# The causal mask on the diagonal: a matmul into the scores in place of a minimum over the exponentials

## What was changed

For each diagonal step the score matmul of each of the two key tiles is followed by a second matmul, identity times cm, that accumulates into the 128 columns on the diagonal. cm now holds -3e38 above the diagonal and 0 elsewhere. VectorE's minimum with cm, and the signal p_own behind it, are gone; the values' matmul of a diagonal step waits for the exponentials, or for the block mask where the step has one.

```diff
         for j in range(2):
             ...
             mm = e.matmul(pair[g % 2][:, j, c:512], lhsT=kT[s][:, kt * 128:(kt + 1) * 128],
                           rhs=qT[s][:, t * 512 + c:(t + 1) * 512], start=True, stop=True)
+            if n >= 2 * t:
+
+                if g == 0 and j == 0:
+                    e.wait_ge(masks_set.sem, masks_set.at["cm"])
+                mm = e.matmul(pair[g % 2][:, j, c:c + 128], lhsT=ident[:, :], rhs=cm[:, :], start=False, stop=True, skip_group_check=True)
         mm.then_inc(score_mm.sem, 1)
 ...
         if masked_cols(t, n):
             e.wait_ge(p_sel.sem, p_sel.at[h, i])
-        elif n >= 2 * t:
-            e.wait_ge(p_own.sem, p_own.at[h, i])
         else:
             e.wait_ge(p_exp.sem, p_exp.at[h, i])
 ...
-        e.tensor_scalar(out=cm[:, :], in0=kf[:, 0:128], scalar1=0.0, scalar2=BIG,
-                        op0=ALU.is_ge, op1=ALU.mult).then_inc(masks_set.sem, 1)
+        e.tensor_scalar(out=cm[:, :], in0=kf[:, 0:128], scalar1=0.0, scalar2=-BIG,
+                        op0=ALU.is_lt, op1=ALU.mult).then_inc(masks_set.sem, 1)
 ...
-        if n >= 2 * t:
-
-            own = bass.AP(tensor=p, offset=(n - 2 * t) * 256, ap=[[1024, 128], [512 + 128, 2], [1, 128]])
-            e.wait_ge(p_exp.sem, p_exp.at[h, i])
-            e.tensor_tensor(out=own, in0=own, in1=cm[:, :].unsqueeze(1).to_broadcast([128, 2, 128]), op=ALU.min).then_inc(p_own.sem, 1)
```

More of the change, by code:

```diff
@@ L509, in build_nc @@
     score_mm, p_exp, pv_mm = sig("score_mm", ST), sig("p_exp", ST), sig("pv_mm", ST)
-    p_own = sig("p_own", [(h, i) for h, i in ST if STEPS[i][1] >= 2 * STEPS[i][0]])
     p_sel = sig("p_sel", [(h, i) for h, i in ST if masked_cols(*STEPS[i])])
```

## The computation

```python
gate = einsum('bhsd,bhnd->bhsn', q, k_mean)          # past blocks only
_, sel = lax.top_k(gate, 3)
s_own = einsum('bhqd,bhkd->bhqk', qc, k_own) * scale
s_own = where(kpos[None, :] <= qpos[:, None], s_own, NEG_INF)
s_sel = where(validc, einsum('bhqd,bhqrkd->bhqrk', qc, k_sel) * scale, NEG_INF)
p = softmax(concatenate([s_sel, s_own], -1))
out = p_sel @ v_sel + p_own @ v_own
```

## The kernel as it stood

| what | value |
|---|---|
| time, median of 3 runs (lowest to highest) | 1761.97 us (1761.16 to 1762.71) |
| time of the profiled execution | 1762.4 us |
| its span on the slowest core (all cores) | 1760.9 us (1755.4 to 1760.9) |
| busy: TensorE / VectorE / ScalarE / GpSimd | 1667.9 / 1257.8 / 996.2 / 181.5 us |
| chain that ended last: TensorE / VectorE / issue / ScalarE | 86 / 6 / 3 / 2 % |

### Its profile

One profiled execution on the slowest core, in us unless ns is written; L12 is line 12 of the kernel. 1 busy time (PEld: TensorE's weight loads), 2 busy tenths in 40 slices (PEclk: granted clock), 3 DMA queues, 4 the chain that ended last, 5 costly groups with the idle time before them and its releaser, 6 DMA issues.

```text
span 1760.9 us, 30056 instructions; the slowest of 8 cores (1755.4 to 1760.9 us)
## 1 busy us (share of the span) xinstructions
PE 1667.9 (95%) x9464; PEld 830.0 (47%) x9648; DVE 1257.8 (71%) x2048; ACT 996.2 (57%) x1719; POOL 181.5 (10%) x233
## 2 busy tenths in 40 slices
PE   5999999999999999999989989998899999999996
PEld 1454445444444444444456653666444444444442
DVE  4466526539996279973888876887799972699826
ACT  3742284228884068852356651666689850688623
POOL 0011101100000000000132320232000000000000
PEclk9999999999999999999999999999999999999998
DMA  8646554732212322243022233133022212222305
GB/s 217 110 61 87 100 90 61 112 57 34 40 29 34 47 42 37 33 87 55 1 52 53 53 59 70 32 69 68 3 49 38 40 26 49 48 37 33 52 7 191
DMA packets 45545, 103.99 MB, mean 59 GB/s; under 512 B 3728, under 2 KB 16016, under 8 KB 44752
## 3 DMA queue, kind: packets, MB, share of 16 engines
q0 software_dynamic: 23040, 68.17, 26.4%
q1 hardware_dynamic: 22352, 33.90, 6.6%
HBM read 159.59 MB, written 10.62 MB: 97 GB/s over the span
## 4 chain that ended last, share of the span: by engine, by line
PE 86%; DVE 6%; issue 3%; ACT 2%; DMA 2%; DVEq 0%; ACTq 0%; POOL 0%; SPq 0%; POOLq 0%
PE pb L736 17%; PE pair L736 17%; PE pair L756 10%; PE pb L756 7%; PE pair L661 6%; PE pb L812 5%; PE pair L696 5%; PE pair L647 4%; PE pb L858 3%; PE pb L922 2%; PE pair L898 2%; PE pb L647 2%; PE pb L696 2%; PE pb L614 2%; DVE pT L1371 1%
## 5 line engine op out<-in xcount | busy, mean ns | idle before, releaser
L736 PE MATMUL pair<-yT,wslot 128*128 128x512 bf16 x1380 | 309.8, 379 | 1.5
L736 PE MATMUL pb<-yT,wslot 128*128 128x512 bf16 x1380 | 309.3, 379 | 1.5
L1282 DVE SCALAR_TENSOR_TENSOR tu<-au,cst,tu 128x512 f32<-128x512 f32 x352 | 263.8, 749 | 16.7 <-ACT tu L1040 4.2
L1282 DVE SCALAR_TENSOR_TENSOR tg<-ag,cst,tg 128x512 f32<-128x512 f32 x352 | 263.1, 748 | 5.3 <-ACT tg L1040 4.9
L1085 ACT ACTIVATE pT<-pair 128x1024 bf16<-128x1024 f32 (+1 forms) x160 | 148.9, 936 | 122.9 <-PE pair L898 120.0
L736 PEld LDWEIGHTS pb<-yT,wslot 128*128 128x128 bf16 x1408 | 137.8, 98 | 166.1
L736 PEld LDWEIGHTS pair<-yT,wslot 128*128 128x128 bf16 x1408 | 137.7, 98 | 166.1
L1456 POOL DMA_DIRECT2D wslot<-wts x148 | 83.3, 564 | 1232.5 <-PE pb L736 617.9
L956 ACT ACTIVATE sqb<-hT 128x512 bf16<-128x512 f32 x132 | 77.6, 622 | 205.0 <-DVE hT L1290 86.6
L1035 ACT ACTIVATE ag<-pair 128x512 f32<-128x512 f32 x88 | 52.6, 597 | 149.8 <-PE pair L736 149.3
L812 PE MATMUL pb<-yT,wslot 128*128 128x512 bf16 x504 | 126.8, 383 | 10.6 <-DVE r L1327 9.0
(11 more groups left out here) (140 smaller groups left out, 2366.6 us busy)
## 6 DMA issues: line engine op xcount, KB each, us to landing
wslot<-wts POOLq DMA_DIRECT2D x84, 512.0 KB, 5.9
wslot<-wts POOLq DMA_DIRECT2D x40, 256.0 KB, 4.3
wslot<-wts POOLq DMA_DIRECT2D x24, 352.0 KB, 4.6
hT<-xT SPq DMA_DIRECT2D x8, 1024.0 KB, 10.0
mrep<-maskrows SPq DMA_DIRECT2D x16, 384.0 KB, 6.8
outT<-hT SPq DMA_DIRECT2D x3, 2048.0 KB, 6.9
mrep<-maskrows SPq DMA_DIRECT2D x8, 512.0 KB, 4.3
wxd<-wts POOLq DMA_DIRECT2D x8, 352.0 KB, 9.4
```

The costliest lines, as they stand in the source:

```text
L736: mm = e.matmul(pb[bank], lhsT=wu[:, k, b, :], rhs=yT[:, k, ts(tt)], start=k == 0, stop=k == 7)
L1282: e.scalar_tensor_tensor(out=t[:, i, :], in0=a[:, lo:lo + 512], scalar=cw(l, chunk, k), in1=t[:, i, :], op0=ALU.mult, op1=ALU.add).then_in ...
```

## On the chip

The edit hardly moved the run time (+0.23%).

| | before | after |
|---|---|---|
| time, median of 11 runs each | 1761.36 us (1759.82 to 1762.71) | 1765.32 us (1763.86 to 1767.67) |
| ratio, 95% interval | | 1.0023 (1.0015 to 1.0031) |
| profiled execution, its span | 1762.4, 1760.9 us | 1765.51, 1764.0 us |

The account below looks back on a forecast made before the run. The prediction took TensorE to bound most of the attention stage, but not all. Plus 9.5 us for mask matmuls, minus 11 for deleted minima, gave about 1.5 us less: 1760.5 us, range 1752 to 1769.

Parts of the forecast that it names:

- That TensorE bounds the stage, and that the added matmuls lie on its path: Attention stage: TensorE, busy 342.5 of 379 us, bounds most of it; 8.3 to 11.3 us of matmuls nearly all on path.
- The price of a mask matmul, 65 to 88 ns: Diagonal steps: 128 added TensorE matmuls, priced from value projection (65 ns) and identity turn (88 ns), cost 8.3 to 11.3 us.
- That no wait would come between a score and the mask that is added to it: Diagonal steps on TensorE: mask matmul accumulates back to back on the score's columns, as value projection does, without extra wait.
- The relief, 10 to 11 us for 32.1 us of minima taken off VectorE: TensorE's waits on VectorE: 6 us back on nm, 3 to 4 on the block mask, 1 on the rest.
- That the diagonal minimum's time ahead of the gates is TensorE's time: Ahead of the gates, once a head: VectorE is behind, so the 1.36 us minimum beside GpSimd's rotary sum delays TensorE.
- The other side that was named: Waits on nm and block mask hang on rotary products and stay; plus 11 minus 3, 1770 us; slower overall given 0.32.

## Looking back

### Why the prediction was wrong: VectorE's time was not TensorE's

The prediction added 9.5 us for the mask matmuls, took 11 us off for the deleted minima, and came to 1.5 us less. The kernel became 4.0 us slower (1.0023, 1.0015 to 1.0031): 1765.32 us lies inside the range of 1752 to 1769 that was given, but the change went the other way. The main cause is TensorE's own added work: with the mask matmuls added to the kernel before and nothing taken away it takes 6.7 us more (1.0038), and what the change takes off VectorE gives back 1.6 us (with the mask matmuls left out of the changed kernel the time is 0.9991 of before, 0.9981 to 1.0000).

- **That TensorE bounds the stage, and that the added matmuls lie on its path:** right. In the attention stage TensorE was busy 345.6 of 380 us before and 351.1 after, on a core with complete records, and the added matmuls showed in the time.
- **The price of a mask matmul, 65 to 88 ns:** too high. 128 of them measured 6.7 us (4.4 to 8.8) where 9.5 was put into the sum, 52 ns each, and in the trace the next matmul starts 55 to 57 ns behind all but two of them. The prices were the busy time of two groups divided by their counts, which counts a modelled end in each run of matmuls that lies under the next ones; by their starts the same matmuls, of the value projection and of the turn through the identity, are 56 and 55 ns apart. The Trainium skill, "TensorE: Matmul & The Clock Gate", section "Back-to-back issue gap", gives about 81 ns for a stream of weight loads and matmuls of 128 columns and about 56 for one alone. The trace agrees with the second, also where such pairs stream (the value projection), and not with the first; by the first, 128 would have been 10.4 us (an estimate).
- **That no wait would come between a score and the mask that is added to it:** right. A mask matmul starts 215 ns (median) behind the score matmul of 512 columns that it adds to, and with the mask matmuls left out the next matmul starts 215 ns behind it too.
- **The relief, 10 to 11 us for 32.1 us of minima taken off VectorE:** the step that failed. It was 1.6 us, and 3.3 at most. I had taken 6 of the 8.6 us that TensorE waits for the gate mask; 2.6 came back, and 0.9 of these only because added matmuls run where TensorE had waited (with the mask matmuls added and the minima kept the wait is 7.7 us, with the minima gone and no mask matmuls 6.9). I had taken 3 to 4 of the 12.2 us that it waits for the block-mask minimum; 1.1 came back between the slowest cores of the two traces.
- **That the diagonal minimum's time ahead of the gates is TensorE's time:** wrong, and it is the core of the error. The minimum took 1.36 us there and 0.28 at its median. The difference was GpSimd's rotary sum of 1.52 us, and whichever operation with both inputs in SBUF VectorE started next during that sum lasted until 0.08 to 0.28 us behind its end: the diagonal minimum before (1.36 us), the block-mask minimum once that was deleted (0.41 to 1.49), the gates' first operation when the gates were put ahead of both (0.21 to 1.29). So the gates came 0.20 us sooner for a deleted 1.36 (in the head that was looked at). With the sum itself cut to 16 columns in six heads the wait on the gate mask fell from 8.6 to 3.2 us, and the median time from 1761.12 to 1756.38 us (the interval of the ratio, 0.9960 to 1.0013, is wide for one long run).
- **Where the 32.1 us went:** only 18 of them were the minima's own length (64 at 0.28 us), the other 14 were the hold of 13 minima beside a sum. Seven of these holds passed to the block-mask minimum, six went away. The rest went into waiting: VectorE stood idle for TensorE 6.9 us longer ahead of the rotary products and 13.9 us longer ahead of the reciprocals. Together with the 7.6 us that the block-mask minimum grew by, that is 28.4 us.
- **The other side that was named** (the waits stay, 11 - 3, 1770 us) had the direction right, but its relief was twice the measured one and its matmuls were priced too high. It hung the waits that stay on the rotary products; for the wait on the gate mask the run with the sum cut shows GpSimd's sum instead.

On VectorE's contention the Trainium skill, "GPSIMD Engine Reference", section "Specifications", says that GpSimd shares its memory interfaces with VectorE, with contention for operations that have two inputs in SBUF. The trace agrees: the operations that were held here have two such inputs, and the first rotary products, with one input in PSUM, stay at 693 ns in every run, though 34 of them start during a sum in the trace of before.

What stays open: the wait on the block-mask minimum, 11 to 13 us on the slowest core of every trace in which the gates were left in their place, was hardly shortened by anything that was tried, and what would shorten it was not looked for. On the cores with complete records it was 10.0 to 11.8 us before and 8.5 to 11.4 after, so what came back of it is known to about 2 us only; the wait on the gate mask differs by 0.1 us between cores. The time that came back, 1.6 us, is known to within 0 to 3.3.

### What to carry to other kernels

An operation that reads several times its median beside another engine's may be paying for that other engine: then deleting it can hand the delay to the next in the queue (here in 7 of 13 places), so count only its undisturbed length as saved, and look at what will stand there afterwards. Here one engine was busy nine tenths of the stage: work moved onto it from a neighbour cost its full length, 6.7 us, and of the neighbour's 32.1 us 1.6 came back, nearer to the 0.8 us of waits that ended on just the deleted operation than to all the waits on that neighbour. Price a small matmul by the distance to the start of the next one, not by its length or its group's busy time: its group's busy time put two groups here at 65 and 88 ns that start 56 and 55 ns apart.

### What the runs showed of the hardware that was not expected

A mask matmul of 128x128 with its own weight load, accumulating into columns that the matmul just before it writes, cost TensorE 52 ns (6.7 us for 128, 4.4 to 8.8; 55 to 57 ns from start to start in the trace, at a granted clock of 1.00), with no wait for that matmul's end.

An operation of VectorE's with two inputs in SBUF that starts during GpSimd's sum of 1.52 us is held past the sum's end, whatever its own size (0.28, 0.41 and 0.21 us became 1.36, 1.49 and 1.29, and, elsewhere in the stage, 0.68 became 1.76), while one already running when the sum starts keeps its length (0.68 us, 28 times in the trace of before). The sum pays as well: it takes 1.52 us where such a minimum of 0.68 us was running when it began, and 1.26 to 1.27 beside VectorE operations that read PSUM.
